# Convolution units as plain float32 products, and another order of the recurrence gates, in a one-layer hybrid decoder trunk

**Profile.** One profiled execution on the slowest core, in us unless ns is written; L12 is line 12 of the kernel. 1 busy time (PEld: TensorE's weight loads), 2 busy tenths in 40 slices (PEclk: granted clock), 3 DMA queues, 4 the chain that ended last, 5 costly groups with the idle time before them and its releaser, 6 DMA issues.

```text
span 511.4 us, 5652 instructions; the slowest of 8 cores (502.3 to 511.4 us)
## 1 busy us (share of the span) xinstructions
PE 446.0 (87%) x1995; PEld 335.6 (66%) x1995; DVE 357.9 (70%) x655; ACT 231.3 (45%) x340; POOL 6.5 (1%) x24
## 2 busy tenths in 40 slices
PE   0567999999698487999999999899999699999874
PEld 0455888777587276994576667576644488888663
DVE  2889995942667682956599776748434489987775
ACT  2366343122343476412343332235325688776672
POOL 5000000000000000000000000000000000000000
PEclk9978999999979595559999999799999799999998
DMA  7997813243342431329828978974659689999971
GB/s 176 358 331 257 259 55 109 98 109 130 113 161 68 138 135 36 127 83 269 309 87 272 286 269 262 289 303 164 247 191 323 239 291 318 341 340 320 323 276 41
DMA packets 34572, 108.67 MB, mean 212 GB/s; under 512 B 7536, under 2 KB 8432, under 8 KB 34544
## 3 DMA queue, kind: packets, MB, share of 16 engines
q1 hardware_dynamic: 30384, 107.28, 63.0%
q10 hardware_dynamic: 4160, 1.03, 1.0%
HBM read 106.74 MB, written 0.52 MB: 210 GB/s over the span
## 4 chain that ended last, share of the span: by engine, by line
PE 70%; DVE 12%; DMA 10%; ACT 4%; issue 4%; SPq 0%; DVEq 0%; ACTq 0%
PE PS L1059 18%; PE PS L933 14%; PE PS L890 9%; PE PS L1042 8%; DMA RAWU<-units 5%; PE PS L1120 4%; PE PS L1274 4%; PE PS L1099 3%; PE PS L956 3%; DMA X<-x 2%; PE PS L1108 2%; DMA WM<-mod 2%; DVE XR L1471 1%; DVE CACC L1512 1%; DVE ST L1485 1%
## 5 line engine op out<-in xcount | busy, mean ns | idle before, releaser
L344 DVE TENSOR_TENSOR LOU<-RAWU,HIU 128x1024 fp32r<-128x1024 f32 x45 | 54.2, 1223 | 48.6 <-ACT HIU L338 48.3
L1059 PE MATMUL PS<-RAWU,OWNH 128*128 128x512 f32 x128 | 62.7, 623 | 0.6 <-DVE GM L1670 0.6
L338 ACT ACTIVATE HIU<-RAWU 128x1024 fp32r<-128x1024 f32 x45 | 46.7, 1055 | 6.8 <-DMA RAWU<-units 6.8
L763 ACT ACTIVATE PT<-PS 128x512 f32<-128x512 f32 (+1 forms) x32 | 16.6, 543 | 67.9 <-PE PS L1108 67.9
L933 PE MATMUL PS<-HH,HIU 128*128 128x512 f32 (+2 forms) x160 | 37.3, 385 | 0.8 <-ACT V L713 0.8
L1322 DVE CUSTOM_DVE_ANT_0 MP<-MP,CROW,COLS 128x1024 f32<-128x1024 f32 x24 | 30.2, 1281 | 10.6 <-DMA MP<-mod_rest 10.4
L1059 PEld LDWEIGHTS PS<-RAWU,OWNH 128*128 128x128 f32 x128 | 23.4, 199 | 21.1 <-issue 20.0
L956 PE MATMUL PS<-XR,WAX 128*128 128x512 f32 x32 | 20.5, 775 | 16.4 <-ACT RA L645 16.4
L933 PE MATMUL PS<-HH,LOU 128*128 128x512 f32 (+2 forms) x160 | 34.7, 370 | 0.0
L933 PE MATMUL PS<-HL,HIU 128*128 128x512 f32 (+2 forms) x160 | 34.7, 369 | 0.0
L933 PEld LDWEIGHTS PS<-HH,HIU 128*128 128x128 f32 x160 | 29.9, 232 | 6.3 <-issue 2.7
(11 more groups left out here) (253 smaller groups left out, 909.8 us busy)
## 6 DMA issues: line engine op xcount, KB each, us to landing
RAWU<-units SPq DMA_DIRECT2D x119, 512.0 KB, 7.2
MP<-mod_rest SPq DMA_DIRECT2D x24, 512.0 KB, 7.0
RAWX<-units SPq DMA_DIRECT2D x21, 512.0 KB, 9.9
WM<-mod SPq DMA_DIRECT2D x16, 512.0 KB, 11.7
X<-x SPq DMA_DIRECT2D x8, 512.0 KB, 12.6
RAWU<-mod_rest SPq DMA_DIRECT2D x8, 512.0 KB, 5.5
BM<-b_merge SPq DMA_DIRECT2D x3, 512.0 KB, 5.9
ST<-ST ACTq DMA_DIRECT2D x4, 252.0 KB, 4.2
```

Source lines behind the costliest of these rows:

```text
L338: act.activation(high_half(name), raw(name), ACT.Copy).then_inc(s["w_hi"], 1)
L344: dve.tensor_tensor(low_half(name), raw(name), high_half(name).bitcast(F32), ALU.subtract).then_inc(s["w_lo"], 1)
L1059: last = pe.matmul(out, h[:, k, :], w[:, i, :], start=(k == 0), stop=(k == nk - 1))
```

**Old kernel.**

| | before |
|---|---|
| time, median of 2 runs | 516.44 us |
| time of the profiled execution | 513.2 us |
| span of that execution, slowest core (3) | 511.4 us (cores 502.3 to 511.4) |
| TensorE busy | 446.0 us (87%) |
| VectorE busy | 357.9 us (70%) |
| ScalarE busy | 231.3 us (45%) |
| chain that ended last | PE 70%, DVE 12%, DMA 10%, ACT 4%, issue 4% |

**Reference program.**

```python
h = rms_norm(x, norm_mix) * (1.0 + sc1) + sh1
u_conv, u_q, u_kv, u_gate, u_lx, u_lg = split(h @ w_in)
# conv branch: 512 channels, 31 taps
a, g = split(u_conv, 2)
v = a * sigmoid(g)
y_conv = silu(layer_norm(causal_depthwise_conv(v, w_dw, b_dw))) @ w_o
# attention branch: compressed, selected and windowed keys; k_c and v_c are
# gathered into overlapping blocks of 32 rows and go through gelu(blk @ w1) @ w2
# recurrent branch (RG-LRU), 512 channels
xr = causal_depthwise_conv(u_lx, w_conv, b_conv)           # 4 taps
r = sigmoid(xr @ w_a + b_a);  i = sigmoid(xr @ w_x + b_x)  # block diagonal
a = exp(-8 * r * softplus(-lam))
b = sqrt(1 - a * a) * (i * xr)
h_t = a_t * h_(t-1) + b_t
y_lru = h * gelu(u_lg) @ w_o
# then: merged = sum of sigmoid(h @ w_merge + b) * y; x += g1 * (merged @ w_out); SwiGLU; norm
```

**Change tried.** The eight convolution units g0 to g3 and a0 to a3 become whole units: no halves are made of them, and TensorE multiplies the raw weights with OWNH, which now holds 158 positions in float32 and lies where four of the six slots for high halves were. OWNH is made earlier. The tanh of r goes into the channel group's own part of LXT, the buffer of the projection; RA then takes the second tanh and the root; the tanh of i has two buffers. The products and steps are put in another order on ScalarE, TensorE and VectorE.

```diff
-WHOLE = ("w1", "mod", "lg", "q", "gate_", "out_", "wo")
+CONV_UNITS = tuple(f"{v}{i}" for v in "ga" for i in range(4))
+WHOLE = ("w1", "mod", "lg", "q", "gate_", "out_", "wo") + CONV_UNITS
...
-HI_SLOT, HI_BEFORE, _ = slots(SPLIT, NHI, NHIX, False)
+HI_SLOT, HI_BEFORE, _ = slots(SPLIT, NHI, NHIX, False, (2, 3, 4, 5))
...
-        RI = at("RI", [P, S], F32, 156)
+        RI = [at("RI0", [P, S], F32, 156), at("RI1", [P, S], F32, 112)]
...
-        OWNH = at("OWNH", [P, KT, P], F32, 179.5)
+        OWNH = at("OWNH", [P, KT, NCV], F32, 116)
+        OWN_ROWS = OWNH[:, :, HALO:NCV]
...
@@ ScalarE
-                if c:
-                    act.wait_ge(s["lru_done"], c)
-                act.activation(RA[:], PS[:, 6:8, :], ACT.Tanh, bias=col("lru_ba", c), scale=0.5).then_inc(s["r_out"], 1)
+                act.activation(LXT[:, c, :], PS[:, 6:8, :], ACT.Tanh, bias=col("lru_ba", c), scale=0.5).then_inc(s["r_out"], 1)
             def lru_i(c):
                 act.wait_ge(s["i_mm"], c + 1)
-                act.activation(RI[:], PS[:, 6:8, :], ...)
+                if c >= 2:
+                    act.wait_ge(s["lru_done"], c - 1)
+                act.activation(RI[c % 2][:], PS[:, 6:8, :], ...)
+            def lru_a(c):
                 act.wait_ge(s["r_out"], c + 1)
                 act.wait_ge(s["sp_ready"], 2)
+                if c:
+                    act.wait_ge(s["lru_b"], c)
+                act.activation(RA[:], LXT[:, c, :], ACT.Tanh, ...).then_inc(s["lru_tanh"], 1)
+                act.activation(LXT[:, c, :], LXT[:, c, :], ACT.Exp, ...).then_inc(s["lru_exp"], 1)
...
             lru_r(0)
+            lru_i(0)
+            lru_a(0)
             cross(0)
-            lru_i(0)
             put(KALL[:, 0:S], 4, S, unit_used("ks"), "ks_out")
+            lru_r(1)
             hi("kw")
             lru_root(0)
-            lru_r(1)
             put(VST[:], 4, S, unit_used("vs"), "vs_out")
+            lru_i(1)
             hi("vw")
-            lru_i(1)
+            lru_a(1)
             hidden(0)
             put_window(KALL[:, S:], unit_used("kw"), "kw_out")
-            hi("g0")
+            lru_r(2)
             lru_root(1)
-            lru_r(2)
-            cross(1)
             put_window(VWT[:], unit_used("vw"), "vw_out")
-            hi("g1")
+            lru_i(2)
...
-            lru_i(2)
-            hi("a0")
             act.wait_ge(s["vt_mm"], 1)
             act.activation(V[:, 0:NB, :], PS[:, 4:6, :], ACT.Copy).then_inc(s["vt_out"], 1)
-            hi("a1")
+            lru_a(2)
+            cross(1)
             act.wait_ge(s["vt_mm"], 2)
             act.activation(V[:, NB:, :] ...)
+            lru_r(3)
             lru_root(2)
+            gate_sigmoid(0)
             hidden(1)
-            hi("g2")
-            lru_r(3)
-            gate_sigmoid(0)
             lru_i(3)
-            hi("g3")
+            lru_a(3)
             act.wait_ge(s["cout_mm"], 2)
             act.activation(VC[0:NCMP, :], ...)
-            hi("a2")
-            hi("a3")
+            gate_sigmoid(1)
             lru_root(3)
-            gate_sigmoid(1)
...
@@ TensorE
+            def conv_in(pair, v, bank):
+                for h in range(2):
+                    name = f"{v}{2 * pair + h}"
+                    w = raw(name).rearrange("p (k n) -> p k n", k=KT)
+                    wait_raw(pe, name)
+                    for k in range(KT):
+                        last = pe.matmul(PS[:, bank + h, 0:NCV], w[:, k, :], OWNH[:, k, :], start=(k == 0), stop=(k == KT - 1))
+                    last.then_inc(s["w_mm"], 1)
...
             pe.wait_ge(s["vw_out"], 1)
+            turn_values(VST, NB)
+            pe.wait_ge(s["vt_out"], 1)
+            turn_values(VWT, KW // P)
+            pe.wait_ge(s["own_ready"], 1)
+            pe.wait_ge(s["kvc_ready"], 1)
             compress_in(1)
             lru_gate(0, 3)
...
+            pe.wait_ge(s["vt_out"], 2)
+            conv_in(0, "g", 4)
+            conv_in(0, "a", 0)
+            lru_gate(1, 3)
+            compress_out(1)
+            pe.wait_ge(s["g_out"], 1)
+            conv_in(1, "g", 4)
+            pe.wait_ge(s["i_out"], CC)
+            conv_in(1, "a", 6)
...
@@ VectorE
             lru_conv(0)
+            lru_conv(1)
             low("ks")
-            lru_conv(1)
-            mod_rows(0, 0, 4)
+            stage(0)
+            mod_rows(0, 0, 2)
             low("vs")
-            stage(0)
...
+            lru_scan(0, lambda: mod_rows(0, 2, 4))
+            lru_conv(2)
             low("kw")
-            mod_rows(0, 4, 6)
-            lru_scan(0)
             low("vw")
-            lru_conv(2)
-            mod_rows(0, 6, 8)
-            low("g0")
-            lru_scan(1, lambda: stage(1))
-            low("g1")
+            own_h()
+            masks()
+            mod_rows(0, 4, 5)
+            stage(1)
+            lru_scan(1, lambda: mod_rows(0, 5, 6))
             lru_conv(3)
-            low("a0")
+            lru_scan(2, lambda: mod_rows(0, 6, 7))
+            mod_rows(0, 7, 8)
             ffn_scale()
-            low("a1")
-            lru_scan(2)
-            low("g2")
-            low("g3")
             dve.wait_ge(*unit_used("w1v1"))
...
             def conv_first():
-                conv_values(0)
-                low("a2")
-                low("a3")
-                taps(0, 0, 6)
+                taps(0, 0, 5)
+            conv_values(0)
             lru_scan(3, conv_first)
-            taps(0, 6, 11)
+            taps(0, 5, 11)
             conv_values(1)
             taps(0, 11, 22)
```

More of the change, by code:

```diff
@@ L99, with slots @@
 NRLX, NHIX = 4, 4
-def slots(units, n, extra, extra_first):
+def slots(units, n, extra, extra_first, lent=()):
     slot, before, count, last = {}, {}, {}, {}
@@ L106, in slots @@
     for u in units:
+        if lent and u == AT["ks"]:
+            ring = [i for i in ring if i not in lent]
         if u == AT["fi00"]:
             more = list(range(n, n + extra))
+            ring = list(lent) + ring
             ring = more + ring if extra_first else ring + more
@@ L274, in build @@
             w_mm lam_abs lam_exp sp_ready dve_step lx_mm lx_out xr_step xr_ready r_mm i_mm r_out
-            i_out lru_tanh lru_exp lru_v lru_sqrt lru_step lru_done ks_out vs_out kw_out vw_out vt_mm vt_out
+            i_out lru_tanh lru_exp lru_v lru_sqrt lru_b lru_step lru_done ks_out vs_out kw_out vw_out vt_mm vt_out
             st_ready st_crossed cb_ready hid_ready cout_mm kvc_ready g_out cv_ready cv_masked conv_step
@@ L460, in load_b_merge @@
                 else:
-                    sp.wait_ge(*unit_used("a3"))
+                    sp.wait_ge(*unit_used("vw"))
                     sp.wait_ge(s["own_ready"], 1)
@@ L490, in _ @@
                 load_unit(f"q{k}")
-            sp.wait_ge(*unit_used("a3"))
-            sp.wait_ge(s["own_ready"], 1)
             load_b_merge(0)
@@ L642, in lru_r @@
                     act.wait_ge(s["halved"], 1)
-                if c:
-                    act.wait_ge(s["lru_done"], c)
-                act.activation(RA[:], PS[:, 6:8, :], ACT.Tanh, bias=col("lru_ba", c), scale=0.5).then_inc(s["r_out"], 1)
+                act.activation(LXT[:, c, :], PS[:, 6:8, :], ACT.Tanh, bias=col("lru_ba", c), scale=0.5).then_inc(s["r_out"], 1)
             def lru_i(c):
                 act.wait_ge(s["i_mm"], c + 1)
-                act.activation(RI[:], PS[:, 6:8, :], ACT.Tanh, bias=col("lru_bx", c), scale=0.5).then_inc(s["i_out"], 1)
+                if c >= 2:
+                    act.wait_ge(s["lru_done"], c - 1)
+                act.activation(RI[c % 2][:], PS[:, 6:8, :], ACT.Tanh, bias=col("lru_bx", c), scale=0.5).then_inc(s["i_out"], 1)
+            def lru_a(c):
                 act.wait_ge(s["r_out"], c + 1)
                 act.wait_ge(s["sp_ready"], 2)
-                act.activation(LXT[:, c, :], RA[:], ACT.Tanh, bias=SP4[:, c:c + 1], scale=SP4[:, c:c + 1]).then_inc(s["lru_tanh"], 1)
-                act.activation(RA[:], RA[:], ACT.Exp, bias=NSP4[:, c:c + 1], scale=NSP4[:, c:c + 1]).then_inc(s["lru_exp"], 1)
+                if c:
+                    act.wait_ge(s["lru_b"], c)
+                act.activation(RA[:], LXT[:, c, :], ACT.Tanh, bias=SP4[:, c:c + 1], scale=SP4[:, c:c + 1]).then_inc(s["lru_tanh"], 1)
+                act.activation(LXT[:, c, :], LXT[:, c, :], ACT.Exp, bias=NSP4[:, c:c + 1], scale=NSP4[:, c:c + 1]).then_inc(s["lru_exp"], 1)
             def lru_root(c):
                 act.wait_ge(s["lru_v"], c + 1)
-                act.activation(LXT[:, c, :], LXT[:, c, :], ACT.Sqrt, scale=0.25).then_inc(s["lru_sqrt"], 1)
+                act.activation(RA[:], RA[:], ACT.Sqrt, scale=0.25).then_inc(s["lru_sqrt"], 1)
             def cross(a):
@@ L982, in compress_out, with turn_values @@
                 last.then_inc(s["cout_mm"], 1)
+            def conv_in(pair, v, bank):
[6 more added lines that the diff above has]
+                    last.then_inc(s["w_mm"], 1)
+            def turn_values(src, n):
```

(58 more changed lines are left out.)

**After the run.** Run time went down by 5.3%.

| | before | after |
|---|---|---|
| time, median | 517.12 us (10 runs) | 487.81 us (11 runs) |
| ratio of the times | | 0.9468 (95% interval 0.9428 to 0.9509) |
| span of the profiled execution, by core | 502.3 to 511.4 us | 475.9 to 486.6 us |
| TensorE busy | 446.0 us | 425.9 us |
| VectorE busy | 357.9 us | 349.0 us |

The medians take in every execution, and the ratio leaves out those in which one die ran at a lower clock (the longest before took 559.44 us), so the ratio stands for 27.5 us where the medians lie 29.3 us apart. The last two lines, read from each core's timeline, say where the gain lies: nearly all of it ahead of attention (27.1 us); what follows takes about as long as before. These are the slices of the page of the kernel after (12.2 us each), same lines as before.

What follows compares the result with a forecast made beforehand. TensorE was taken to carry the chain between 137 and 253 us, stretched by gate waits and split convolution products. Gains 17.4 + 16.4 + 4, less 8 and 2, made 28 us: 488 us, range 480 to 504.

Steps and rivals of the forecast that it cites:

- Plain products take 18.6 us in place of 36: Convolution units on TensorE: 64 plain products, 128 records at 145 ns, replace 192 split ones; 17.4 us less.
- The clock would be full under them: Plain convolution products on TensorE: expected at the full clock; at the low one, twice 18.6 is 37 us, nothing gained.
- The three waits of 16.4 us go: TensorE's waits of 4.31, 9.11 and 2.94 us for the tanh of r in the recurrence gates should go, 16.4 us.
- eight high and eight low halves leave ScalarE and VectorE; little of that counts by itself: Convolution units' halves no longer made on ScalarE and VectorE; little counted by itself, no term in the sum.
- The sum: Forecast gain over the whole kernel: 17.4 + 16.4 + 4 - 8 - 2 = 28 us, giving 488 us.
- Some 4 us of gate products at the lower clock come back: Gate products on TensorE, run at the lower clock behind the waits for the tanh of r: some 4 us gained.
- The crossing: Second crossing, issued behind channel 2's decay gate: TensorE should wait some 8 us ahead of the second compression, given back.
- VectorE sets the end and costs 2 us: Behind the last scan, VectorE's taps (some 14 us) and split of the keys set the end; 2 us given back.
- the 26 taps that were counted: VectorE work behind the last scan: 26 taps of two records, near 0.27 us a record, some 14 us.

**Why the prediction was right.**

The prediction was 488 us, in a range of 480 to 504; the median is 487.81 us. The main cause of the outcome is one of the two that it named: the convolution products. Made plain in the old order they brought 18.8 us (516.3 to 497.5 us), and in the new order 12.3 us (503.1 to 490.8 us). The second cause is the new order and buffers: 13.2 us with the units still split (516.3 to 503.1 us), 6.7 us once they are plain. Together they brought 25.6 us in these runs. Step by step, a mean being that of the eight cores' timelines:

- **Plain products take 18.6 us in place of 36.** Right. They take 17.4 us (8.62 and 8.81 us in the chain of waits), 137 ns a record where 145 had been estimated from products of 127 columns. The 36 us were those of the slow cores: the split products took 37 us on five cores and 27 to 28 us on three, where the clock had come back, so the mean gain is 16.1 us (33.5 to 17.4).
- **The clock would be full under them.** Right, and tested: in the old order, directly behind a wait of 2.5 us for the tanh of r, the plain products were back at the full clock within some ten records on all eight cores (13.1 to 14.4 us for 96 records), where the split products had stayed at the lower clock on five of the eight. In the kernel before, 144 split products in a row kept the lower clock for 30.64 us, and the plain lg products directly behind them lost only 1.3 us to it (11.74 against 10.46 us). Yet the split products are not bound to the lower clock: in the new order most of theirs ran at 1.06 us for eight, the full one, until TensorE waited 4.32 us for a low half; in the mean they took 24.8 us there. What decides whether the clock comes back under them was not settled.
- **The three waits of 16.4 us go, because the tanh of r has its own buffer.** The waits went; the reason was wrong for the largest. With the single buffer kept and only the halves of the convolution units gone, the wait of 9.11 us was 2.5 to 3.8 us. VectorE had stood in front of scan 1 with the low half of g0, itself waiting for ScalarE. So the step that missed is "eight high and eight low halves leave ScalarE and VectorE; little of that counts by itself": it counts about 6 us there. The sum did not suffer, since the buffer of its own takes the same wait away. It is one of the reasons why the two parts of the change, 18.8 and 13.2 us alone, give 25.6 and not 32.0; another is that the new order by itself brings back most of the clock under the split products.
- **Some 4 us of gate products at the lower clock come back.** About right: 3.78, 3.47 and 3.78 us before, against 1.88, 1.98 and 1.88 us for the three that stand there after, so 5.3 us; but the products of r of channel 2, behind a new wait, now take 3.09 us, 1.2 us more. In the mean all gate products gave 2.7 us.
- **The crossing (a copy of the staged values to the other half of the partitions, ahead of the second compression) gives back 8 us.** Size nearly right, cause half right. TensorE waits 6.08 us (5 to 9 by core), and the compression behind takes 6.73 us, at the lower clock for a part, instead of 3.73, 9 us in all (8.5 in the mean). Only the place in ScalarE's order was blamed. Issued 10 us earlier, the crossing kept no TensorE waiting on five of the eight cores, but on the other three it needed 14 us to land, and the time fell by 5.8 us (490.75 to 484.92 us). In a second session the early crossing took 487.75 us, and with the weight loads held back until it had landed 482.73 us, 5.0 us less; it landed within 4.6 to 5.4 us and no core waited. And with plain products in the old order, where the crossing had its old place, TensorE waited 2.0 to 6.8 us for it too. So the transfer is slow because the convolution units' weights are issued beside it; this is shown for the early place, and in the late one the loads were not held back. The Trainium skill, "DMA: Bandwidth & Descriptors", section "Queues, rings and completion order", says that each DMA engine goes round between the queues that have work, a packet at a time; that the transfer grew from 5.2 to 14.1 us with the weights beside it agrees with it.
- **VectorE sets the end and costs 2 us.** Not so: the keys were split at 217.3 us, 3 us before TensorE had worked its way to the first score. Of the 26 taps that were counted, 17 stand ahead of the split of the keys.
- **Left out of the sum:** the gate weights of channel 2 load behind a weight unit whose slot a modulation row holds. TensorE waits 1.97 us for them (1.8 to 2.7 by core). Also left out, on the other side: the low-half waits of three cores (1.2 us in the mean) and the lower clock at the start of the lg products (1.4 us) went with the split products.

That the time came out to the microsecond is luck, since small errors cancelled. In the mean of the cores, the convolution products gave 1.3 us less than forecast, the gate products 1.3 us less and the crossing cost 0.5 us more, and the gate weights cost 2.1 us; against that stand 2 us for VectorE that were not spent, and the 1.2 and 1.4 us of the last point.

**What to carry to other kernels.**

A product that reuses its weights for few columns is not made cheap by splitting it into fast ones: count records and weight loads, and count the halves' work on the other engines where it stands in line, ahead of a scan or a root that TensorE waits for. When two parts of a change take away the same loss, each alone shows more than its share; run both halves before adding them up. A small transfer that the chain waits for is not only issued early: the large loads are held until it has landed.

**What the runs showed of the hardware.**

- Split products of 158 columns cost more than their columns let expect. In the timelines, from one start to the next, products of fp32r took 227 ns at 512 columns, 147 ns at 320 and 112 ns at 158, where a line through the first two gives 79; at the lower clock 213 ns at 158. By the Trainium skill, "TensorE: Matmul & The Clock Gate", section "LDWEIGHTS (loading the stationary operand)", a load of 128 columns comes to an estimate of 107 ns. The 112 ns at the full clock are near it, the 213 ns at the lower one are not; the records of the loads themselves last 193 and 333 ns. That the weight load sets the 112 ns is not shown.
- A plain product is two records, and one of 158 columns took 275 ns. The Trainium skill, "FP8 and Floating Point Precision", section "TensorE Precision Notes", counts four passes for true float32; the estimate from it, 4 x 158 columns at 2.4 GHz, is 263 ns. The 275 ns are near it.
- Of the crossing's two transfers of 252 KB between partitions, the slower took from issue to landing, over the eight cores, 4.5 to 4.7 us in the kernel before, 6.4 to 10.1 us in the kernel after, 7.6 to 14.1 us with the convolution units' loads issued right behind it, and 4.6 to 5.4 us with those loads held back.
- The clock came back under plain float32 products where split ones kept it low: 144 split products of 158 columns ran for 30.64 us at the lower clock on the slowest core, and the 24 plain records of 512 columns behind them lost 1.3 us to it. On three other cores the clock rose under the split ones too, until a wait of 2.6 to 3.7 us.
